# Retention's state update and output in a hybrid decoder step: two products of 256 and 128 columns in place of three of 128

## The chip, the cores and the metric

The kernel runs on one core of one Trainium2 chip. The metric is the device time of one execution in microseconds (us), given as the median of the runs.

## The reference

One decoder layer is computed for a prompt of 2048 tokens and for 8 sequences of 8 new tokens. It has two branches behind one input projection `z = h @ w_in`: multi-scale retention (4 heads of 128) and multi-head latent attention. The change touches retention for the prompt, which runs over chunks of 128 tokens:

```
a      = (q @ k.T) * decay                       # per head, 128 x 128, lower triangle
o      = a @ v + (q @ state) * q_decay
state  = gamma**128 * state + (k * k_decay).T @ v
o      = o / sqrt(mean(o**2) + eps) * silu(gate)  # per head
```

The rest of the layer (attention over the prompt and over a paged cache, the branch projections, the merge, the last norm) isn't touched.

## The kernel before

Every float32 product is made of three: each operand is split into a high half and a low half (high = the value rounded to the type that TensorE multiplies in one pass, low = what is left), and `three` (lines 62 to 67) adds high x high, high x low and low x high in PSUM. The low x low product is left out. Line 65 is the first, line 66 the one with the moving operand's low half, line 67 the one with the stationary operand's low half; all products of the kernel that are made in this way carry these lines.

The function `front` is the first stage. It runs the input projection (42 column tiles of w_in, in 4 sections of 512 prompt tokens; the first section carries the 64 new tokens too) and threads the work of the prompt tiles of 128 tokens through it. Its loop counts slots g. In a slot each engine first does its part of the projection and then, through `each_tile`, the step k of a tile, from k=-9 to 11. On TensorE a slot of the last three sections is 12 products of 512 columns (half a column tile of w_in), and one of the first section 24 products of 288. Tiles start ten slots apart, in the second half of each section; in these texts the prompt tiles are numbered 0 to 15, four to a section, and every even step k falls in an even slot. The order of the instructions in each engine's list is the order written in the code; what crosses engines is a semaphore wait, `done(engine, name, tile)`.

The steps that matter here:

- Weights of the projection: SyncE loads a column tile of w_in (L322) in an odd slot, ScalarE makes its high half (L610) and VectorE its low half (L818) at the start of the next even slot, ahead of the tile's step, and TensorE uses them one slot pair later.
- SyncE's list has the next tile's k=-8 in the slot of this tile's k=2: six loads (L373 to L379) that wait, among others, until VectorE has rotated q (semaphore qr), because the tables' buffer is in use until then. Behind them come two gathers and then the weight load L322.
- k=1: TensorE makes q into banks B2 and B3, ScalarE scales it into `qs` (qe), VectorE rotates it (qr).
- k=4: TensorE makes k.T @ v for four heads into bank B4 (semaphore st). VectorE adds it to the state (L914, semaphore s1) and multiplies with gamma (L916, s2).
- k=5: TensorE turns the eight heads of q (L1137) into B2 and B3; ScalarE and VectorE split them (qth, qtl).
- k=6: TensorE makes the output in B1: per head three products with a and v and three with q and the old state. ScalarE copies it (oe), squares it from PSUM (osq) and makes the state's high half; VectorE sums the squares (L931) and GpSimd makes the power (L553) and the state's low half.
- k=7: TensorE makes the keys of the latent attention into B0 and the values into B4. The values wait for s1, because B4 held the state's product. VectorE multiplies the output with the norm (L937, semaphore on).
- k=8: TensorE turns the output (L1161), which waits for on.

The banks B0 to B4 of PSUM are shared by all steps, so who may write which bank is part of the order.

Of the kernel before, what the change touches and what calls it, by code (L numbers as in the profile page):

```python
# [109 lines left out]
def front(nc, T):  # L110
# [46 lines left out]
    with ExitStack() as ctx:  # L157
        sb, ps, sem = kit(nc, ctx)

        def pair(name, shape):  # L160
# [23 lines left out]
        cos, sin, cs = sb("m_cos", [P, P]), sb("m_sin", [P, P]), sb("m_cs", [P, ROPE])  # L184
        zg = sb("m_zg", [P, RH, P])
        qk_hi, qk_lo = pair("m_qk", [P, 2 * RH, P])
        v_hi, v_lo = pair("m_v", [P, RH, RD])
        kt_hi, kt_lo = pair("m_kt", [P, RH, P])
        kn_hi, kn_lo = kt_hi, kt_lo
        a_hi, a_lo = pair("m_a", [P, RH, P])  # L190
# [11 lines left out]
        qt_hi, qt_lo = pair("m_qt", [P, NH, P])  # L202
        ss_hi, ss_lo = (t[:, NH // 2:NH] for t in (qt_hi, qt_lo))
        qd_hi, qd_lo = (t[0:QD, 0:NH // 2].rearrange("p a (b t) -> p (a b) t", b=2) for t in (qt_hi, qt_lo))
        st, (st_hi, st_lo) = sb("m_s", [P, RH, RD]), pair("m_s", [P, RH, RD])
        ct_hi, ct_lo = pair("m_ct", [P, KC, P])
        pe_hi, pe_lo = pair("m_pe", [ROPE, P])
        vs = sb("m_vs", [P, NH, 2 * VD], F32R)
# [16 lines left out]
        x_in, d_in = [sem(f"a_x_in{t}") for t in range(PER)], sem("a_d_in")  # L225
        w_in, z_st = [sem(f"a_w_in{u}") for u in range(2)], [sem(f"a_z_st{j}") for j in range(3)]
        names = ("rotc rots rota rotd qkh qkl vt vh vl kt kth ktl at amk ah al o oe osq red hm hr on ot rog roh rol "
                 "st s1 s2 sh sl csq csr cgh cgl kv csum stats cr cn k1 ke q qe r1 qr qt qth qtl ct cth ctl kn knh knl "
                 "vv vvh vvl").split()
        S = {x: sem("m_" + x) for x in names}  # L230
        zin_qk, zin_c, zin_g = (sem("m_zin_" + x) for x in "qk c g".split())
# [5 lines left out]
            "s_high s_low s_cross s_up s_new s_own s_whole vm_h vm_l sums spread").split())  # L237
        block = ctx.enter_context(nc.Block())

        only_prompt = "st s1 s2 sh sl ct cth ctl kn knh knl vv vvh vvl red ot o".split()  # L240

        def done(eng, name, e):

# [28 lines left out]

        def turned_rows(x):
            return bk[NOPE:QD, B2 + x, 0:4 * NS].rearrange("p (h b t) -> p h b t", b=DEC_B, t=DEC_T)

        def z_at(e):

# [309 lines left out]
        def _(a):  # L587
# [48 lines left out]
            def tile(e, k):  # L636
# [24 lines left out]
                elif k == 1:  # L661
                    done(a, "kt", e)
                    if n:
                        a.wait_ge(st_k, 64 * n)
                    if e == SAMPLE + 1:
                        a.wait_ge(s_up, UNITS)
                    if sample:
                        for h in range(RH):
                            i = a.activation(kt_hi[0:w, h], grid(B4)[0:w, h], ACT.Copy, scale=GAMMA[h] ** DEC_T)
                        i.then_inc(S["kth"], 1)  # L670
                    else:
                        copy(kt_hi[:], grid(B4), "kth")
                    done(a, "q", e)
                    done(a, "cr", e)
                    done(a, "qt", e - 1)
                    for x in range(2):
                        i = a.activation(qs[0:w, 4 * x:4 * x + 4], bk[0:w, B2 + x, 0:4 * QD].rearrange("p (h d) -> p h d", d=QD),
                                         ACT.Copy, scale=rstd[0:w, 1:2])
                    i.then_inc(S["qe"], 1)
                elif k == 2:  # L680
                    done(a, "amk", e)
                    if e:
                        a.wait_ge(st_ro, 32 * e)
                    copy(a_hi[0:w, :, 0:w], am[0:w, :, 0:w], "ah")
                elif k == 3 and not sample:
                    done(a, "ct", e)
                    done(a, "kn", e - 1)
                    done(a, "vv", e - 1)
                    if n:
                        a.wait_ge(st_p, 32 * n)  # L690
                    a.activation(pe_hi[:], bk[0:ROPE, B1, KL:KL + P], ACT.Copy)
                    copy(ct_hi[:], bk[:, B1, 0:KL].rearrange("p (c t) -> p c t", c=KC), "cth")
                elif k == 5:
                    done(a, "qt", e)
                    if e:
                        a.wait_ge(st_q, 32 * e)
                    if e == SAMPLE + 1:
                        a.wait_ge(s_cross, UNITS)
                        a.wait_ge(st_r, 32)
                    if e == LQ_TILE:  # L700
                        a.wait_ge(lq_st, 16 * KC)
                    for x in range(2):
                        out = qd_hi[0:NOPE] if sample else qt_hi[0:QD]
                        rows = slice(0, NOPE if sample else QD)
                        i = a.activation(out[:, 4 * x:4 * x + 4], bk[rows, B2 + x, 0:4 * w].rearrange("p (h t) -> p h t", t=w), ACT.Copy)
                        if sample:
                            i = a.activation(by_seq(qd_hi)[:, 4 * x:4 * x + 4], turned_rows(x), ACT.Copy)
                    i.then_inc(S["qth"], 1)
                elif k == 6 and not sample:
                    done(a, "o", e)  # L710
                    done(a, "ot", e - 1)
                    done(a, "on", e - 1)
                    copy(os[:], grid(B1), "oe")
                    done(a, "al", e)
                    a.activation(osq[:], grid(B1), ACT.Square).then_inc(S["osq"], 1)
                    done(a, "s2", e)
                    copy(st_hi[:], st[:], "sh")
                elif k == 7 and not sample:
                    done(a, "kn", e)
                    copy(kn_hi[:], grid(B0), "knh")  # L720
                    done(a, "vv", e)
                    if n:
                        a.wait_ge(st_v, 16 * n)
                    if e == SAMPLE + 1:
                        a.wait_ge(s_up, UNITS)
                    copy(vs[:, :, 0:VD], bk[:, B4, :].rearrange("p (h d) -> p h d", d=VD), "vvh")
                elif k == (28 if sample else 8):
                    done(a, "rog", e)
                    copy(ro_hi[:, :, 0:w], zg[:, :, 0:w], "roh")
# [57 lines left out]
        def _(v):  # L787
# [55 lines left out]
            def tile(e, k):  # L843
# [65 lines left out]
                elif k == 4 and not sample:  # L909
                    done(v, "st", e)  # L910
                    done(v, "sl", e - 1)
                    if e == 0:
                        v.wait_ge(memset, 5)
                    v.tensor_tensor(st[:], st[:], grid(B4), ALU.add).then_inc(S["s1"], 1)  # L914
                    done(v, "s1", e)
                    v.tensor_tensor(st[:], st[:], bc(gam[:].rearrange("p (a b) -> p a b", b=1), P, RH, RD), ALU.mult).then_inc(S["s2"], 1)  # L916
                elif k == 5:
# [8 lines left out]
                                                by_seq(qd_hi)[:, 4 * x:4 * x + 4].bitcast(F32), ALU.subtract)  # L926
                    i.then_inc(S["qtl"], 1)
                elif k == 6 and not sample:
                    done(v, "osq", e)
                    done(v, "hm", e - 1)  # L930
                    v.tensor_reduce(hs[:], osq[:], AX.X, ALU.add).then_inc(S["red"], 1)  # L931
# [3 lines left out]
                elif k == 7 and not sample:  # L935
                    done(v, "hr", e)
                    v.tensor_tensor(os[:], os[:], bc(hr[:].rearrange("p (a b) -> p a b", b=1), P, RH, RD), ALU.mult).then_inc(S["on"], 1)  # L937
                    done(v, "knh", e)
                    low(kn_lo[:], grid(B0), kn_hi[:], "knl")
                    done(v, "vvh", e)  # L940
                    low(vs[:, :, VD:2 * VD], bk[:, B4, :].rearrange("p (h d) -> p h d", d=VD), vs[:, :, 0:VD], "vvl")
                elif k == 8 and not sample:
                    done(v, "ot", e)
                    v.wait_ge(zin_g, 16 * (e + 1))
                    v.tensor_tensor(zg[:], grid(B1), zg[:], ALU.mult).then_inc(S["rog"], 1)
# [83 lines left out]
        def _(p):  # L1029
# [13 lines left out]
            def project(g):  # L1043
# [16 lines left out]
                for k in range(NKT) if s == 0 else range(4 * h, 4 * h + 4):  # L1060
# [8 lines left out]
                    if c == NC - 1 and s + 1 < SEC:  # L1069
                        if s == 0 and h == 1 or s:  # L1070
                            if k:
                                turn(s + 1, k - 1)
                            if k == NKT - 1:
                                turn(s + 1, k)

            def tile(e, k):
                w, sample = width(e), e == SAMPLE
                if k == 0:
                    p.wait_ge(zin_c, 48 * (e + 1))
                    done(p, "knl", e - 1)  # L1080
                    done(p, "amk", e - 1)
                    if e == SAMPLE + 1:
                        p.wait_ge(s_whole, 1)
                    if e == LQ_TILE:
# [43 lines left out]
                    p.transpose(bk[0:ROPE, B1, KL:KL + P], ke[:], ident[:]).then_inc(S["ct"], 1)  # L1128
                elif k == 4 and not sample:
                    done(p, "ktl", e)  # L1130
                    for h in range(RH):
                        i = three(p, bk[:, B4, h * RD:(h + 1) * RD], kt_hi[:, h], kt_lo[:, h], v_hi[:, h], v_lo[:, h], True, True)
                    i.then_inc(S["st"], 1)
                elif k == 5:
                    done(p, "qr", e)
                    for h in range(NH):
                        i = p.transpose(bk[0:QD, B2 + h // 4, (h % 4) * w:(h % 4 + 1) * w], qs[0:w, h], ident[0:w, 0:w])  # L1137
                    i.then_inc(S["qt"], 1)
                elif k == 6 and not sample:
# [1 line left out]
                    done(p, "ctl", e)  # L1141
                    done(p, "sl", e - 1)
                    for h in range(RH):
                        out = bk[:, B1, h * RD:(h + 1) * RD]
                        three(p, out, a_hi[:, h], a_lo[:, h], v_hi[:, h], v_lo[:, h], True, False)
                        i = three(p, out, qk_hi[:, h], qk_lo[:, h], st_hi[:, h], st_lo[:, h], False, True)
                    i.then_inc(S["o"], 1)
                elif k == 7 and not sample:
                    for a in range(NH // 2):
                        for c in range(KC):  # L1150
                            i = three(p, bk[:, B0, a * P:(a + 1) * P], uk_hi[:, c, a * P:(a + 1) * P], uk_lo[:, c, a * P:(a + 1) * P],
                                      ct_hi[:, c], ct_lo[:, c], c == 0, c == KC - 1)
                    i.then_inc(S["kn"], 1)
                    done(p, "s1", e)
                    for c in range(KC):
                        i = three(p, bk[:, B4, :], ct_hi[:, c], ct_lo[:, c], uv_hi[:, c], uv_lo[:, c], c == 0, c == KC - 1)
                    i.then_inc(S["vv"], 1)
# [1237 lines left out]
```

## Time and profile before

| | |
|---|---|
| median of 3 runs | 2503.46 us (2502.97 to 2506.39) |
| the profiled execution's own time | 2504.78 us |
| its span, first to last instruction | 2503.0 us |
| TensorE busy | 2398.6 us, 96% of the span |
| VectorE, ScalarE, GpSimd busy | 1400.0, 1085.6, 634.7 us |
| granted TensorE clock, mean | 0.979 of full speed |

Busy time is a share of the span; matmuls are pipelined and their ends are modelled, so that the distance between two starts says more about TensorE's pace than the length of one. In a row of the order of time, the bracket at the end is the time that the engine stood idle before the instruction and what ended it. The windows view gives, for a stretch in us from the start of the span, the busy time of each engine with the number of instructions, and the granted clock (1.00 is 2.4 GHz, 0.50 is 1.2 GHz).

### The profile page before, as it was taken

Reading aid. Unit: us, or ns where it says so; the run is one execution under the profiler, and the core shown is the slowest. Engines: PE = TensorE matmul, PEld = TensorE weight load, DVE = VectorE, ACT = ScalarE, POOL = GpSimd, SP = SyncE. Lnnn points to the kernel's source line nnn. Section 1 sums busy time; section 2 is a strip of 40 time slices with the busy share of each in tenths; the row PEclk is TensorE's granted clock in tenths of the full one; section 3 lists DMA queues with packets and bytes.
Section 4 is the critical chain, followed back from the end, with each engine's and each line's share of the span. In section 5 each row is a group of like instructions: output and inputs, shape, how many; then the busy total and the mean of one; then the engine's idle time right before and its main releaser. Section 6 shows DMA issues by size and latency. Waiting matters only on the chain. (4 is left out here: it accounts for less than half of the span.)

```text
span 2503.0 us, 41799 instructions
## 1 busy us (share of the span) xinstructions
PE 2398.6 (96%) x14842; PEld 2127.8 (85%) x14842; DVE 1400.0 (56%) x2551; ACT 1085.6 (43%) x2282; POOL 634.7 (25%) x532
## 2 busy tenths in 40 slices
PE   6999999999999999999997999899999998899998
PEld 6999987778877888788886888789999998789887
DVE  4335544345543555435455999778888885333342
ACT  3223432134331343313335777568888884111111
POOL 0023312124300333003322767622000011323222
PEclk9999999999999999999998999889999999899999
DMA  6678876678777788666756444254334423665651
GB/s 201 193 183 222 215 196 180 188 193 240 211 227 193 197 234 218 202 166 166 197 162 206 152 153 155 64 156 121 87 97 108 108 72 96 167 192 147 165 180 58
DMA packets 495889, 417.19 MB, mean 167 GB/s; under 512 B 56129, under 2 KB 447042, under 8 KB 488514
## 3 DMA queue, kind: packets, MB, share of 16 engines
q1 hardware_dynamic: 475186, 391.17, 56.7%
q10 hardware_dynamic: 18768, 17.04, 2.2%
q0 software_dynamic: 1728, 6.29, 0.8%
q8 instruction: 120, 1.97, 0.3%
q14 instruction: 87, 0.71, 0.1%
HBM read 307.65 MB, written 144.49 MB: 181 GB/s over the span
## 5 line engine op out<-in xcount | busy, mean ns | idle before, releaser
L65 PE MATMUL a_bank<-a_h_hi,a_w_hi 128*128 128x512 f32 (+3 forms) x1680 | 607.6, 362 | 14.0 <-DVE a_w_lo L818 8.8
L67 PE MATMUL a_bank<-a_h_hi,a_w_lo 128*128 128x512 f32 (+3 forms) x1680 | 595.3, 354 | 0.0
L66 PE MATMUL a_bank<-a_h_lo,a_w_hi 128*128 128x512 f32 (+3 forms) x1680 | 594.8, 354 | 0.0
L610 ACT ACTIVATE a_w_hi<-a_w_raw 128x1024 fp32r<-128x1024 f32 x168 | 175.3, 1043 | 444.4 <-PE a_bank L67 266.0
L65 PEld LDWEIGHTS a_bank<-a_h_hi,a_w_hi 128*128 128x128 f32 (+1 forms) x1680 | 314.7, 187 | 61.5 <-DVE a_w_lo L818 13.2
L67 PEld LDWEIGHTS a_bank<-a_h_hi,a_w_lo 128*128 128x128 f32 (+1 forms) x1680 | 314.2, 187 | 44.2
L66 PEld LDWEIGHTS a_bank<-a_h_lo,a_w_hi 128*128 128x128 f32 (+1 forms) x1680 | 315.1, 188 | 38.6
L818 DVE TENSOR_TENSOR a_w_lo<-a_w_raw,a_w_hi 128x1024 fp32r<-128x1024 f32 x168 | 220.0, 1310 | 203.2 <-ACT a_w_hi L610 202.9
L1916 DVE TENSOR_TENSOR t_pt<-t_bank,t_pt 128x512 fp32r<-128x512 f32 (+3 forms) x320 | 188.8, 606 | 32.1 <-ACT t_pt L1854 28.2
L1868 ACT ACTIVATE t_prob<-t_bank,t_nm 128x512 f32<-128x512 f32 (+3 forms) x320 | 195.6, 623 | 14.8 <-DVE t_nm L1936 12.3
L1854 ACT ACTIVATE t_pt<-t_bank 128x512 fp32r<-128x512 f32 (+3 forms) x320 | 162.5, 538 | 33.5 <-PE t_bank L2013 28.0
L1391 POOL TENSOR_TENSOR p_nat<-p_lat,p_nat 128x1024 fp32r<-128x1024 f32 x64 | 152.7, 2389 | 63.1 <-DVE p_nat L1504 35.5
L2013 PE MATMUL t_bank<-k_ident,t_prob 128*128 128x128 f32 x1088 | 162.5, 274 | 2.8 <-DVE t_pt L1916 1.6
L831 DVE COPY a_zo<-a_bank 128x512 f32<-128x512 f32 (+2 forms) x90 | 53.7, 596 | 198.4 <-PE a_bank L67 198.4
L527 POOL TENSOR_TENSOR m_zs<-m_zs,m_sin 128x1024 f32<-128x1024 f32 (+1 forms) x17 | 39.6, 2327 | 405.3 <-DMA m_cs<-in_cs_pe 405.3
L2013 PEld LDWEIGHTS t_bank<-k_ident,t_prob 128*128 128x128 f32 x1088 | 127.0, 141 | 15.1 <-issue 6.7
L1931 DVE TENSOR_REDUCE t_mx<-t_bank 128x1 f32<-128x512 f32 x192 | 131.4, 684 | 12.3 <-PE t_bank L67 10.6
L2267 DVE TENSOR_TENSOR y_mm<-y_bank,y_mg 128x512 f32<-128x512 f32 (+1 forms) x64 | 45.1, 707 | 102.9 <-POOL y_m_lo L2206 54.8
L2225 ACT ACTIVATE y_m_hi<-y_mm 128x256 fp32r<-128x256 f32 (+1 forms) x64 | 27.2, 425 | 156.1 <-POOL y_mm L2204 156.1
L1655 PE MATMUL p_bank<-p_nat,p_pt 128*128 128x256 f32 x528 | 83.6, 302 | 5.4 <-POOL p_nat L1391 5.3
L2028 PE MATMUL t_bank<-t_pt,t_vt 128*128 128x256 f32 x544 | 84.4, 291 | 0.0
L1495 DVE TENSOR_TENSOR p_lt<-p_bank,p_lt 128x512 fp32r<-128x512 f32 x144 | 83.6, 619 | 1.4 <-ACT p_lt L1420 1.2
(374 smaller groups left out, 5415.6 us busy)
## 6 DMA issues: line engine op xcount, KB each, us to landing
a_w_raw<-in_w_in SPq DMA_DIRECT2D x164, 512.0 KB, 4.6
between_zT<-a_zo SPq DMA_DIRECT2D x164, 256.0 KB, 3.9
between_LAT<-in_lat_pool SPq DMA_DIRECT2D x256, 128.0 KB, 2.7
p_lat<-between_LAT SPq DMA_DIRECT2D x64, 512.0 KB, 3.2
y_mg<-between_zT SPq DMA_DIRECT2D x112, 128.0 KB, 2.3
a_x<-in_x_prompt SPq DMA_DIRECT2D x16, 512.0 KB, 5.7
m_zt<-between_zT SPq DMA_DIRECT2D x16, 512.0 KB, 4.7
m_zs<-between_zT SPq DMA_DIRECT2D x32, 256.0 KB, 5.7
```

The lines of the kernel that those rows point to most:

```text
L65: pe.matmul(out, lh, rh, start=start, stop=False)
L66: pe.matmul(out, lh, rl, start=False, stop=False)
L67: return pe.matmul(out, ll, rh, start=False, stop=stop)
L610: a.activation(w_hi[:, i % 2, :, 0:m], w_raw[:, i % 2, :, 0:m], ACT.Copy).then_inc(w_his, 1)
L818: v.tensor_tensor(w_lo[:, i % 2, :, 0:m], w_raw[:, i % 2, :, 0:m], w_hi[:, i % 2, :, 0:m].bitcast(F32), ALU.subtract).then_inc(w_los, 1)
L1391: g.tensor_tensor(nat[t % 3][1][0:rows, 0:n], src, nat[t % 3][0][0:rows, 0:n].bitcast(F32), ALU.subtract).then_inc(S["nl"], 1)
L1854: a.activation(pt[:, c % 4, 0:n, 0], bk[:, 5 + c % 2, 0:n * P].rearrange("p (m q) -> p m q", q=P), ACT.Copy).then_inc(S["hi"], 1)
L1868: a.activation(prob[:, s, j, 0:n], bk[:, j, 0:n], ACT.Exp, bias=nm[:, s, e:e + 1], accum_out=total[:, h, t, first_k // G:first_k // G + 1] ...
L1916: v.tensor_tensor(pt[:, c % 4, 0:n, 1], bk[:, 5 + c % 2, 0:n * P].rearrange("p (m q) -> p m q", q=P), pt[:, c % 4, 0:n, 0].bitcast(F32), A ...
L1931: v.tensor_reduce(mx[:, s, j:j + 1], bk[:, j, 0:n * P], AX.X, ALU.max).then_inc(S["mxs"], 1)
L2013: i = p.transpose(bk[:, 5 + c % 2, m * P:(m + 1) * P], prob[:, g % 2, j, m * P:(m + 1) * P], ident[:])
L2028: i = p.matmul(bk[:, 7, 2 * P * e:2 * P * (e + 1)], vt[u][:, k0 + m], pt[:, c % 4, m].rearrange("p x q -> p (x q)"), start=(k0 + m == 0), ...
```

## The change

The high and low halves of v and of the split state are put side by side in one buffer each, so that one product with the stationary operand's high half takes both as a moving operand of 256 columns. A second product of 128 columns adds the stationary low half x the moving high half into the first 128 columns. The two column halves of the result are added by VectorE. State and output then take two banks instead of one: the state's product goes to B2 and B3, the output to B0 and B1, and the keys of k=7 to B2. The state is added in two steps (semaphores s0 and s1); the output is copied by ScalarE (oh), completed by VectorE (oe) and squared from SBUF. The wait for s1 moves from the values of k=7 to the turn of q at k=5; new waits of TensorE are qe at k=4, qtl at k=7 and oe at the next tile's k=0.

```diff
         qk_hi, qk_lo = pair("m_qk", [P, 2 * RH, P])
-        v_hi, v_lo = pair("m_v", [P, RH, RD])
+        v_both, s_both = sb("m_v", [P, 2, RH, RD], F32R), sb("m_s_split", [P, 2, RH, RD], F32R)
+        (v_hi, v_lo), (st_hi, st_lo) = ((t[:, 0], t[:, 1]) for t in (v_both, s_both))
         kt_hi, kt_lo = pair("m_kt", [P, RH, P])
...
         qd_hi, qd_lo = (t[0:QD, 0:NH // 2].rearrange("p a (b t) -> p (a b) t", b=2) for t in (qt_hi, qt_lo))
-        st, (st_hi, st_lo) = sb("m_s", [P, RH, RD]), pair("m_s", [P, RH, RD])
+        st = sb("m_s", [P, RH, RD])
         ct_hi, ct_lo = pair("m_ct", [P, KC, P])
...
         names = ("rotc rots rota rotd qkh qkl vt vh vl kt kth ktl at amk ah al o oe osq red hm hr on ot rog roh rol "
-                 "st s1 s2 sh sl csq csr cgh cgl kv csum stats cr cn k1 ke q qe r1 qr qt qth qtl ct cth ctl kn knh knl "
+                 "oh st s0 s1 s2 sh sl csq csr cgh cgl kv csum stats cr cn k1 ke q qe r1 qr qt qth qtl ct cth ctl kn knh knl "
                  "vv vvh vvl").split()
...
-        only_prompt = "st s1 s2 sh sl ct cth ctl kn knh knl vv vvh vvl red ot o".split()
+        only_prompt = "oh st s0 s1 s2 sh sl ct cth ctl kn knh knl vv vvh vvl red ot o".split()
...
             return bk[NOPE:QD, B2 + x, 0:4 * NS].rearrange("p (h b t) -> p h b t", b=DEC_B, t=DEC_T)
+
+        def part(k, x):
+
+            return bk[:, k:k + 2].rearrange("p b (h x d) -> p (b h) x d", h=2, x=2)[:, :, x]
...
                     done(a, "on", e - 1)
-                    copy(os[:], grid(B1), "oe")
+                    copy(os[:], part(B0, 0), "oh")
+                    done(a, "oe", e)
                     done(a, "al", e)
-                    a.activation(osq[:], grid(B1), ACT.Square).then_inc(S["osq"], 1)
+                    a.activation(osq[:], os[:], ACT.Square).then_inc(S["osq"], 1)
                     done(a, "s2", e)
...
                     done(a, "kn", e)
-                    copy(kn_hi[:], grid(B0), "knh")
+                    copy(kn_hi[:], grid(B2), "knh")
                     done(a, "vv", e)
...
                         v.wait_ge(memset, 5)
-                    v.tensor_tensor(st[:], st[:], grid(B4), ALU.add).then_inc(S["s1"], 1)
+                    v.tensor_tensor(st[:], st[:], part(B2, 0), ALU.add).then_inc(S["s0"], 1)
+                    done(v, "s0", e)
+                    v.tensor_tensor(st[:], st[:], part(B2, 1), ALU.add).then_inc(S["s1"], 1)
                     done(v, "s1", e)
...
                 elif k == 6 and not sample:
+                    done(v, "oh", e)
+                    v.tensor_tensor(os[:], os[:], part(B0, 1), ALU.add).then_inc(S["oe"], 1)
                     done(v, "osq", e)
...
                     done(v, "knh", e)
-                    low(kn_lo[:], grid(B0), kn_hi[:], "knl")
+                    low(kn_lo[:], grid(B2), kn_hi[:], "knl")
                     done(v, "vvh", e)
...
+            def both(out, lh, ll, r, start, stop):
+
+                p.matmul(out.rearrange("p (x d) -> p x d", x=2), lh, r, start=start, stop=False)
+                return p.matmul(out[:, 0:RD], ll, r[:, 0], start=False, stop=stop)
+
             def tile(e, k):
...
                     done(p, "amk", e - 1)
+                    done(p, "oe", e - 1)
                     if e == SAMPLE + 1:
...
                     done(p, "ktl", e)
+                    done(p, "qe", e)
                     for h in range(RH):
-                        i = three(p, bk[:, B4, h * RD:(h + 1) * RD], kt_hi[:, h], kt_lo[:, h], v_hi[:, h], v_lo[:, h], True, True)
+                        i = both(bk[:, B2 + h // 2, h % 2 * 2 * RD:(h % 2 + 1) * 2 * RD], kt_hi[:, h], kt_lo[:, h], v_both[:, :, h], True, True)
                     i.then_inc(S["st"], 1)
...
                     done(p, "qr", e)
+                    if not sample:
+                        done(p, "s1", e)
                     for h in range(NH):
...
                     for h in range(RH):
-                        out = bk[:, B1, h * RD:(h + 1) * RD]
-                        three(p, out, a_hi[:, h], a_lo[:, h], v_hi[:, h], v_lo[:, h], True, False)
-                        i = three(p, out, qk_hi[:, h], qk_lo[:, h], st_hi[:, h], st_lo[:, h], False, True)
+                        out = bk[:, B0 + h // 2, h % 2 * 2 * RD:(h % 2 + 1) * 2 * RD]
+                        both(out, a_hi[:, h], a_lo[:, h], v_both[:, :, h], True, False)
+                        i = both(out, qk_hi[:, h], qk_lo[:, h], s_both[:, :, h], False, True)
                     i.then_inc(S["o"], 1)
                 elif k == 7 and not sample:
+                    done(p, "qtl", e)
                     for a in range(NH // 2):
                         for c in range(KC):
-                            i = three(p, bk[:, B0, a * P:(a + 1) * P], uk_hi[:, c, a * P:(a + 1) * P], uk_lo[:, c, a * P:(a + 1) * P],
+                            i = three(p, bk[:, B2, a * P:(a + 1) * P], uk_hi[:, c, a * P:(a + 1) * P], uk_lo[:, c, a * P:(a + 1) * P],
                                       ct_hi[:, c], ct_lo[:, c], c == 0, c == KC - 1)
                     i.then_inc(S["kn"], 1)
-                    done(p, "s1", e)
                     for c in range(KC):
```

## Rows read from the trace of the kernel before

**Rows 1.** Windows view, second section: span, busy time (instructions) by engine, TensorE's clock, DMA.
```profile
480.00:700.00 220.00, 214.26 (x1139) 181.58 (x1138) 109.84 (x163) 81.02 (x133) 66.35 (x42) 0.99 0.79 213
```

**Rows 2.** Order of time, TensorE, state step of tile 5: start us, length us, engine, line, tensors.
```profile
590.18 0.27 PE L67 MATMUL a_bank<-m_v_hi,m_kt_lo 128*128 128x128 f32 x1
...
591.18 0.27 PE L67 MATMUL a_bank<-m_v_hi,m_kt_lo 128*128 128x128 f32 x1
```

**Rows 3.** Order of time, TensorE, branch products of the last stage, 11 starts apart.
```profile
2169.79 0.28 PE L65 MATMUL y_bank<-y_ro_hi,y_wr_hi 128*128 128x256 f32 x1
...
2171.07 0.28 PE L67 MATMUL y_bank<-y_ro_hi,y_wr_lo 128*128 128x256 f32 x1
```

**Rows 4.** Order of time around tile 5, steps k=4 and k=5: SyncE, TensorE, VectorE.
```profile
582.81 0.38 SPq L373 DMA_DIRECT2D m_zt<-between_zT  x1
...
588.49 0.57 SPq L322 DMA_DIRECT2D a_w_raw<-in_w_in  x1
...
594.08 1.03 PE L1137 MATMUL a_bank<-a_ident,m_qs 128*96 128x128 f32 x8
...
594.25 1.22 DVE L818 TENSOR_TENSOR a_w_lo<-a_w_raw,a_w_hi 128x1024 fp32r<-128x1024 f32 x1 [5.63 <-ACT a_w_hi L610]
...
595.39 0.68 DVE L914 TENSOR_TENSOR m_s<-m_s,a_bank 128x512 f32<-128x512 f32 x1
...
595.53 0.50 PE L65 MATMUL a_bank<-a_h_hi,a_w_hi 128*128 128x512 f32 x1 [0.41 <-DVE a_w_lo L818]
...
596.10 0.69 DVE L916 TENSOR_TENSOR m_s<-m_s,m_gam 128x512 f32<-128x512 f32 x1
```

**Rows 5.** Order of time, the same steps of tiles 1, 4 and 7.
```profile
233.67 0.68 DVE L914 TENSOR_TENSOR m_s<-m_s,a_bank 128x512 f32<-128x512 f32 x1
...
234.30 1.03 PE L1137 MATMUL a_bank<-a_ident,m_qs 128*96 128x128 f32 x8
...
235.09 0.38 PE L65 MATMUL a_bank<-a_h_hi,a_w_hi 128*128 128x288 f32 x1
...
551.42 0.50 PE L65 MATMUL a_bank<-a_h_hi,a_w_hi 128*128 128x512 f32 x1 [0.16 <-DVE a_w_lo L818]
...
551.89 0.68 DVE L914 TENSOR_TENSOR m_s<-m_s,a_bank 128x512 f32<-128x512 f32 x1
...
681.34 0.69 DVE L914 TENSOR_TENSOR m_s<-m_s,a_bank 128x512 f32<-128x512 f32 x1 [1.31 <-PE a_bank L67]
```

**Rows 6.** Order of time, tile 5: group norm's product, and its reader at k=8.
```profile
605.25 2.87 DVE L937 TENSOR_TENSOR m_os<-m_os,m_hr 128x512 f32<-128x512 f32 x1 [0.90 <-POOL m_hr L553]
...
610.66 0.60 PE L1161 MATMUL a_bank<-a_ident,m_os 128*128 128x128 f32 x4
```

**Rows 7.** Order of time, TensorE, two products behind a gap.
```profile
524.20 0.50 PE L65 MATMUL a_bank<-a_h_hi,a_w_hi 128*128 128x512 f32 x1 [2.83 <-DVE a_w_lo L818]
...
832.77 0.80 PE L65 MATMUL a_bank<-a_h_hi,a_w_hi 128*128 128x512 f32 x1 [2.31 <-DVE a_w_lo L818]
```

**Rows 8.** Windows view, TensorE alone: length, busy (instructions), granted clock, DMA share, GB/s.
```profile
524.00:526.00 2.00, 1.80 (x7) 0.85 0.97 302
526.00:528.00 2.00, 2.00 (x6) 0.50 0.40 137
528.00:530.00 2.00, 2.00 (x12) 0.79 0.49 85
...
832.00:834.00 2.00, 1.23 (x3) 0.65 0.72 214
834.00:836.00 2.00, 2.00 (x6) 0.50 0.54 197
...
1020.00:1022.00 2.00, 0.34 (x5) 1.00 0.65 192
1022.00:1024.00 2.00, 2.00 (x9) 1.00 0.99 280
```

## The prediction

> **What bounds the kernel now.** I read the page first, then the busy time by stage, then the order of time around one tile. TensorE is the engine that sets the end: in the stage that the diff touches it works in 214.26 of 220 us [rows 1], so there a product taken from TensorE's queue is time saved, and a wait put into that queue is time lost. It is the stage in which the 16 prompt tiles are threaded through the input projection: one slot is a projection half (12 products of 512 columns) and then one step k of a tile. The second thing to see is who is late. VectorE runs its list in order, and in an even slot the split of the next weight tile (L818) stands ahead of the tile's step. At k=4 that L818 sits idle for 5.63 us until ScalarE has split a weight tile that has only just landed, so the state's add (L914) begins at 595.39, while TensorE had finished the state products about 4 us earlier and at 594.08 was already turning q at k=5 [rows 2, 4]. Before, nobody minded: only the value product of k=7 waited for that add.
>
> **What the change removes.** In each of 4 heads x 16 tiles there is one group of three products for the state and there are two for the output: 192 groups. Nine starts in a row within a run of 128-column products take 591.18 - 590.18 = 1.00 us, 0.111 each [rows 2]. No row shows such a group with 256 columns beside a 128-column one. The nearest are 256-column products of the same type in the last stage: 11 starts in 2171.07 - 2169.79 = 1.28 us, 0.116 each [rows 3]. So three at 0.111 = 0.333 become 0.116 + 0.111 = 0.227, and 0.106 is saved. From below, a pair can't be expected under two 0.111 steps (saving 0.111); from above, with both at the 256-column step, the saving is 0.101. I take 0.106, since both members keep the step of their own row: 192 x 0.106 = 20.4 us, of which 4 x 0.106 = 0.42 a tile lies in the state step (6.8 in all) and 0.85 a tile in the output step (13.6).
>
> The Trainium skill, "TensorE: Matmul & The Clock Gate", section "Back-to-back issue gap", gives a warm product N/2.4 + 2.5 ns. By it three narrow products cost 3 x 55.8 = 167 ns and the pair 109.2 + 55.8 = 165, so the change would save 0.5 us in the whole kernel. The rows of this case differ, 111 ns at 128 columns, and they decide. What that rule would do is the last rival.
>
> **What it adds, VectorE and ScalarE.** A second state add and an output add, 0.68 us each by L914. Two adds in a row end 0.71 + 0.68 after the first begins (L914 to L916 shows the 0.71); about 0.06 more until TensorE sees it, as from the end of L818 (594.25 + 1.22) to the product at 595.53 [rows 4]. So s1 is seen 1.45 us after the first add begins. That the new add reads runs of 128 from two banks I cost at nothing; the same row bounds it from below, and L937 (2.87 us for as many elements, while GpSimd works) from above [rows 6]. At k=6 ScalarE now waits for the output add before its square, which makes the norm about 0.9 us later. Cover: L937 ends at 608.12 and its reader, the turn of k=8, begins at 610.66 [rows 6]; 2.5 us hide it, and without them it would cost 0.9 x 16 = 14 us. New waits of TensorE on qe (k=4), qtl (k=7) and oe (k=0) cost nothing: their writers are done several slots earlier. VectorE has the room: at L818 it idles 5.63 us [rows 4].
>
> **What it moves, and that is the price.** The state products now land in B2 and B3, where q is turned at k=5, so the turn waits for s1, and behind it in TensorE's queue stands everything. When does the first add begin? It hangs on a chain that TensorE's saving doesn't shorten: SyncE issues the next tile's six loads (from 582.81) as soon as q is rotated, then two gathers, then the weight load at 588.49; L818 begins at 594.25 and the add behind it [rows 4]. The saved 0.42 of the state step lies inside that chain and is swallowed.
>
> For a tile of this kind the turn starts at add + 1.45, the next projection 0.79 later (234.30 to 235.09) [rows 5]. Against the old start of that projection:
> Tile 5: 595.39 + 1.45 + 0.79 - 595.53 = +2.10 (here the old kernel also waited a little, for L818) [rows 4].
> Tile 4, first of its section: 551.89 + 2.24 - 551.42 = +2.71 [rows 5].
> Tile 1 of the first section, whose slots are longer: 233.67 + 2.24 - 235.09 = +0.82 [rows 5].
> Tile 7, last of its section, has no next tile's loads in the chain: its add waits for TensorE itself (1.31 idle, 681.34), so nothing is lost and the 0.42 is kept [rows 5].
> The pattern repeats in each section of four tiles: three that lose, one like tile 7. The first section counts as three of tile 1's kind, the others as one of tile 4's and two of tile 5's each. Sum: 3 x 0.82 + 3 x (2.71 + 2 x 2.10) = 23.2 us lost in 12 tiles, 4 x 0.42 = 1.7 kept in the other four, 13.6 kept in the output step. Net +7.9 us.
>
> **And the clock.** With its products ending 0.42 earlier, TensorE would stand idle at k=5 of tile 5 from about 593.8 to 596.84: 3.0 us, 3.4 in tile 4 (553.34 against about 550.0, the same way), and about 1.1 in section 0. The trace shows what gaps of that size do. After 2.83 us of idleness [rows 7] the granted clock was 0.85, 0.50 and 0.79 in the next three stretches of 2 us (0.50 is the 1.2 GHz level): 0.30 + 1.00 + 0.42 = 1.7 us lost. After 2.31 us [rows 7] it was 0.65 and then 0.50, which cost 0.35 x 1.23 + 1.00 = 1.4 us of work. After a stretch with 1.66 us idle it stayed at 1.00 [rows 8]. So I count nine falls, in sections 1 to 3, at 1.5 us, between the two: 13.5 us. Gaps near 1.1 us with the turns behind them I take for too short; the bounds are no fall at all (0) and twelve at 1.7 (20.4).
>
> **Sum.** +7.9 + 13.5 = +21.4 us on the profiled execution's own 2504.78 (span 2503.0) gives 2526.2. That execution lies 1.3 us above the median of the runs, 2503.46, so the median forecast is 2525 us, 0.9% slower.
>
> **The rivals.**
> Stall without a fall of the clock: +7.9, so 2511.4 in the median. For it: the gaps are cut short by 0.8 us of turns; against it, both rows with gaps over 2.3 us show a fall.
> Faster: the second add is hidden. One place decides, the weight load ahead of L914. The saving of 20.4 us is eaten at a mean stall of 20.4/12 = 1.70 us over TensorE's new pace; my rows give (23.2 + 12 x 0.42)/12 = 2.35. If the weight tile landed 0.65 us earlier in all twelve tiles the change would break even, and if 2.4 us earlier, it would give the whole 20.4: 2483 us. For it: the load takes long enough (issued 588.49, used from 594.25 on) for less traffic to shorten it. Against it: nothing in the diff touches a transfer or the order of SyncE's queue.
> No change that can be measured (within 0.2%, 5.0 us): that same balance, stalls of some 1.7 us and no fall of the clock.
> The saving isn't there (the product rate is that of N/2.4): 23.2 lost, nothing kept, +13.5 for the clock: 2540. Against it: rows 2, measured in this very step.
>
> **Chances and range.** Stall with the clock's fall 0.55, its own range 2516 to 2534 (from 2503.46 + 7.9 with three falls to twelve at 1.7 and a few tenths on each add); stall alone 0.20; balance 0.11; faster 0.09; no saving, or worse, 0.05. The forecast is that of the first. Faster by over 0.2%: 0.09; within 0.2%: 0.13 (the balance and the low edge of the stall alone); slower: 0.78. The range leaves out the faster case, the low half of the balance and the worst case: 2504 to 2535.
>
> **What would show it.** The groups of products with m_kt, m_a and m_qk come as 256- and 128-column products, a pair every 0.22 to 0.23 us. The turn L1137 shows idle time put down to VectorE's second state add, about 3 us in nine tiles, 1 in three, none in four, some 28 to 32 us in all. The granted clock in the slot after it is 0.5 for some 2 to 3 us. VectorE's first state add still begins 12 to 13 us after SyncE's first load of the next tile (582.81 to 595.39). The square at k=6 comes about 0.7 us later after the output copy, with no wait at the turn of k=8. I am wrong if the first add begins much earlier than that after SyncE's load, if the pair takes 0.33 us, or if the clock stays at 1.00 behind a 3 us gap.

## The result, and the profile after

The changed kernel takes 2520.68 us, the median of 4 runs (2519.66 to 2523.68), beside 2503.22 for the kernel before (2499.52 to 2506.39): a ratio of 1.0071, 95% interval 1.0057 to 1.0085. That is 17.5 us slower, where 21.5 were forecast. The profiled execution took 2519.66 us, with a span of 2517.9.

The windows view of the stretch of [rows 1], now of the changed kernel. TensorE is busy for 9.3 us less, and its mean clock is lower.

```profile
480.00:700.00 220.00, 204.92 (x1046) 172.66 (x1045) 110.05 (x166) 78.97 (x129) 63.21 (x39) 0.97 0.75 204
```

The view of waits, TensorE up to 1340 us (line waited at, releaser: us in all, times, longest). Three of its rows in the changed kernel:

```profile
PE a_bank L1156 <- DVE m_s L922: 30.8, 12, 3.8
...
PE a_bank L65 <- DVE a_w_lo L824: 7.3, 4, 4.1
...
PE a_bank L1108 <- DVE m_csr L863: 3.0, 3, 1.4
```

And the two that answer to the last two in the kernel before; the first had none:

```profile
PE a_bank L65 <- DVE a_w_lo L818: 8.8, 10, 2.8
...
PE a_bank L1092 <- DVE m_csr L857: 3.0, 3, 1.4
```

So there is one new wait, the turn of q (now L1156) on VectorE's second state add (L922), 30.8 us in twelve of the 16 tiles, and only 1.5 us of the older wait for weights went into it (how much of that older wait there is differs by execution: a second one of each kernel has 9.8 us before and 5.0 after). The order of time around tile 5 of the changed kernel answers to [rows 4]; the last row is tile 7's turn:

```profile
589.21 0.38 SPq L378 DMA_DIRECT2D m_zt<-between_zT  x1
...
594.43 0.57 SPq L327 DMA_DIRECT2D a_w_raw<-in_w_in  x1
...
598.93 1.06 ACT L615 ACTIVATE a_w_hi<-a_w_raw 128x1024 fp32r<-128x1024 f32 x1 [4.56 <-DMA a_w_raw<-in_w_in]
...
600.03 1.23 DVE L824 TENSOR_TENSOR a_w_lo<-a_w_raw,a_w_hi 128x1024 fp32r<-128x1024 f32 x1 [5.01 <-ACT a_w_hi L615]
...
601.17 0.68 DVE L920 TENSOR_TENSOR m_s<-m_s,a_bank 128x512 f32<-128x512 f32 x1
601.89 0.69 DVE L922 TENSOR_TENSOR m_s<-m_s,a_bank 128x512 f32<-128x512 f32 x1
...
602.72 1.05 PE L1156 MATMUL a_bank<-a_ident,m_qs 128*96 128x128 f32 x8 [2.50 <-DVE m_s L922]
...
691.79 1.03 PE L1156 MATMUL a_bank<-a_ident,m_qs 128*96 128x128 f32 x8
```

Read it downwards: the load of the next tile, the weight load behind it in SyncE's queue, ScalarE's high half, which waits for that load to land, VectorE's split, idle for 5.01 us until the high half is there, the two adds, and the turn 1.55 us after the first add begins. TensorE stood idle for 2.50 us. Tile 7's turn has no wait, since its add isn't behind such a load.

The pairs themselves are as quick as costed (state step of the same tile, order of time): 256-column products start 0.24 and 0.23 us apart, each with its 128-column partner in between.

```profile
596.58 0.34 PE L1088 MATMUL a_bank<-m_v,m_kt_hi 128*128 128x256 f32 x1
...
596.82 0.33 PE L1088 MATMUL a_bank<-m_v,m_kt_hi 128*128 128x256 f32 x1
...
597.05 0.33 PE L1088 MATMUL a_bank<-m_v,m_kt_hi 128*128 128x256 f32 x1
```

By the formula that the prediction took from the Trainium skill ("TensorE: Matmul & The Clock Gate", "Back-to-back issue gap") such a pair is estimated at 165 ns; the rows show 230 to 240. The same section of the Trainium skill calls that formula the gap of an isolated product and says that it under-counts at few columns.

Last, the clock: TensorE alone in the 8 us from the turn on (columns as in [rows 8]), tiles 4, 5, 8, 9, 12 and 13 of the changed kernel.

```profile
555.35:563.35 8.00, 8.00 (x36) 0.66 0.68 177
...
602.72:610.72 8.00, 8.00 (x47) 1.00 0.72 192
...
866.26:874.26 8.00, 8.00 (x47) 1.00 0.60 162
...
911.49:919.49 8.00, 8.00 (x41) 0.79 0.64 164
...
1179.14:1187.14 8.00, 8.00 (x41) 0.82 0.70 186
...
1225.36:1233.36 8.00, 8.00 (x41) 0.79 0.96 265
```

Behind the gaps of the nine turns (2.26 to 3.76 us) the clock fell four times, in tiles 4, 9, 12 and 13: 8 x (0.34 + 0.21 + 0.18 + 0.21) = 7.5 us. Behind the other five, tile 8's gap of 3.48 us among them, it stayed at 1.00. The turn of tile 8, in the order of time:

```profile
866.26 1.05 PE L1156 MATMUL a_bank<-a_ident,m_qs 128*96 128x128 f32 x8 [3.48 <-DVE m_s L922]
```

**The account, tile by tile.** From the end of q's products (k=1) to the output's first turn (k=8), after minus before by the order of time: tiles 0 to 2 +0.29, +0.23, +0.36; tiles 4 to 6 +4.77, +0.73, +1.16; 8 to 10 +2.29, +3.13, +1.46; 12 to 14 +3.17, +2.30, +1.14; the last of each four -1.25 to -1.27. The sum is +21.0 in twelve tiles and -5.0 in four. Outside these steps the two executions differ by +0.9 us up to the end of tile 15 and by -2.0 behind it, which gives the span's +14.9. That +0.9 is a sum of larger pieces of both signs, +3.9 between tiles 3 and 4 and -2.6 between tiles 7 and 8 among them, where the weight waits and the falls of two single executions differ; in the changed kernel's second execution (e12_after_again) the first of these pieces is -4.5.

### The profile page after: what moved, and what is told of

Same layout as the page of the kernel before. It is cut to its first block and busy times, and to the rows that moved or that the text cites. A ratio compares the mean times of both kernels' runs of the same rounds, so it can differ in the third digit from the quotient of the medians.

```text
span 2517.9 us, 41509 instructions
## 1 busy us (share of the span) xinstructions
PE 2385.0 (95%) x14650; PEld 2112.4 (84%) x14650; DVE 1424.1 (57%) x2583; ACT 1088.2 (43%) x2282; POOL 634.9 (25%) x532
## 5 line engine op out<-in xcount | busy, mean ns | idle before, releaser
L558 POOL TENSOR_TENSOR m_hr<-m_hm,a_half 128x4 f32<-128x4 f32 (+1 forms) x17 | 27.2, 1599 | 226.9 <-DVE m_hm L944 206.1
```

## The experiments

Each time stands against runs of the kernel before on the same chip: 2503.86 (25 runs) for e1_banks, e2_wait_s2, e4_order and e8_output, 2501.35 (11) for e3_wait_s1, e6_busy, e9_state and e10_fill, 2502.05 (11) for e11_fill2 and the three repeats.

**The wait alone, without the products (e2_wait_s2, e3_wait_s1).** The kernel before, its turn waiting for the multiplication by gamma (s2), or for the single add (s1):

```diff
                     done(p, "qr", e)
+                    if not sample:
+                        done(p, "s2", e)      # e3_wait_s1: "s1"
```

> The kernel before with one wait more: the turn of q at k=5 waits for the state's product with gamma (L916), which ends when the second add ends in the changed kernel. All products stay as they were. Theory A: the price of the wait alone: 24 us of later projections in twelve tiles and, as in the changed kernel's profile, some 7 us of the lower clock: 2503 + 31 = 2534 us. If the waiting were mostly hidden by what comes behind it, under 2515.

> The kernel before with one wait more: the turn of q waits for the (single) state add s1; every product is as before, nothing is saved. Theory (the wait at the turn is the loss): the same wait for s2 summed to 28.2 us in twelve tiles, and s1 comes one multiplication of about 0.7 us earlier, so some 20 us of waits in twelve tiles, little of it given back, and a few clock falls of about 1.7 us each: 2518 to 2533 us, against 2503.9. Rival (the cost of the change lies in the 256-column products or the second add, and waiting at the turn is hidden): within 5 us of 2503.9.

Measured: 2540.48 (2531.31 to 2549.32), ratio 1.0132 (1.0097 to 1.0167), and 2522.67 (2521.08 to 2527.84), ratio 1.0092 (1.0077 to 1.0107). The waits of e2_wait_s2, then of e3_wait_s1:

```profile
PE a_bank L1139 <- DVE m_s L916: 28.2, 12, 3.5
```

```profile
PE a_bank L1139 <- DVE m_s L914: 18.6, 9, 2.6
```

The wait is enough to make the kernel slower, with no product changed; without the second add it vanishes in three tiles of the first section. In e2_wait_s2 the clock fell after eight of its nine longer turn gaps (2.10 to 3.52 us), which is how the changed kernel had been forecast.

**No wait at the turn, by other banks (e1_banks).** The state goes to B0 and B1, which are free at k=4, and TensorE meets s1 only at k=6:

```diff
-                    v.tensor_tensor(st[:], st[:], part(B2, 0), ALU.add).then_inc(S["s0"], 1)
+                    v.tensor_tensor(st[:], st[:], part(B0, 0), ALU.add).then_inc(S["s0"], 1)
...
-                    done(p, "qe", e)
+                    done(p, "amk", e)
+                    done(p, "ctl", e)
...
-                        i = both(bk[:, B2 + h // 2, h % 2 * 2 * RD:(h % 2 + 1) * 2 * RD], kt_hi[:, h], kt_lo[:, h], v_both[:, :, h], True, True)
+                        i = both(bk[:, B0 + h // 2, h % 2 * 2 * RD:(h % 2 + 1) * 2 * RD], kt_hi[:, h], kt_lo[:, h], v_both[:, :, h], True, True)
...
-                    if not sample:
-                        done(p, "s1", e)
...
                     done(p, "sl", e - 1)
+                    done(p, "s1", e)
```

> The changed kernel with the state's product in banks B0 and B1 instead of B2 and B3, so that the turn of q at k=5 no longer waits for the state's second add; the output at k=6, a slot pair later, waits for it instead. Theory A (the cost is the wait in front of the turn, the saving of the wide product is real): the waits at the turn, 30.8 us in the changed kernel, are gone and no other takes their place; of the 20.4 us that the products save, some 3.4 are swallowed in the eight tiles where the projection behind the turn waits for its weights anyway: 2503 - 17 = 2486 us. Rival B (the pair of products costs TensorE more than its rows say, so that little is saved): 2500 to 2505. Rival C (the two further VectorE adds cost the time wherever their waits stand): 2510 or more.

**No wait, by another order (e4_order).** Banks and waits as changed, but VectorE does the two adds and the multiplication ahead of the weight's split:

```diff
+                each_tile(g, early)
                 if g % 2 == 0 and g // 2 + 1 < NC * SEC:
                     low_w(g // 2 + 1)
```

> The changed kernel with VectorE's three state instructions of k=4 moved ahead of the split of the next weight tile in its list; banks and TensorE's waits stay as changed. Theory A in its sharper form (the add is late only because it is queued behind a split that waits for a weight load): the first add begins within 0.1 us of the last state product in all 16 tiles, the turn no longer waits, and the time is that of the kernel with other banks, 2486 us within 4. If instead VectorE is late for want of time, the turn still waits and the time stays above 2505.

Measured: 2494.56 (2484.56 to 2499.25, 10 runs), ratio 0.9961 (0.9946 to 0.9976), and 2492.57 (2482.41 to 2499.77, 10 runs), ratio 0.9955 (0.9937 to 0.9974). In both the turn's row is gone from the waits, and in e4_order the first add begins 0.04 us after the last state product in all 16 tiles. So the same products and adds make the kernel faster once nothing queues behind them. But both got 9 to 11 us where 17 were expected. The tiles' steps did give them: in the same account e1_banks (its profiled execution, 2490.61 us, lies 4 us under its median) stands at -19.3 us. It had lost 6.3 of these again by the end of tile 15, and the place is between the tiles. TensorE's first product behind the wait for csr in tile 7's step k=0, in e1_banks, and its clock from there on:

```profile
652.63 0.44 PE L1108 MATMUL a_bank<-a_ident,m_zt 128*128 128x128 f32 x2 [1.43 <-DVE m_csr L863]
```

```profile
652.63:654.63 2.00, 2.00 (x9) 0.87 0.86 256
654.63:656.63 2.00, 2.00 (x6) 0.50 0.54 147
656.63:658.63 2.00, 2.00 (x9) 0.77 0.86 190
```

The same two views of this place in the kernel before:

```profile
662.60 0.44 PE L1092 MATMUL a_bank<-a_ident,m_zt 128*128 128x128 f32 x2 [1.43 <-DVE m_csr L857]
```

```profile
662.60:664.60 2.00, 2.00 (x10) 1.00 0.99 293
664.60:666.60 2.00, 2.00 (x10) 1.00 0.48 65
666.60:668.60 2.00, 2.00 (x15) 1.00 1.01 308
```

The same gap, to 0.01 us; 2 x (0.13 + 0.50 + 0.23) = 1.7 us of clock lost in one and none in the other. There are four such gaps (tiles 7 and 11, 1.42 to 1.43 us; the starts of sections 2 and 3, counted from 0, 1.65 to 1.66 us), and e1_banks shows a fall behind all four, the kernel before behind none. A fifth gap of this kind, the start of section 1, is the other way round: behind it e1_banks kept 1.00, and the kernel before fell:

```profile
365.31 0.76 PE L65 MATMUL a_bank<-a_h_hi,a_w_hi 128*128 128x512 f32 x1 [1.66 <-DVE a_h_lo L812]
```

```profile
365.31:370.31 5.00, 5.00 (x16) 0.69 0.76 219
```

The 6.3 us are not clock alone. Ahead of tile 0 and between tiles 3 and 4 e1_banks was 2.5 us quicker, and against that stands, beside the four falls, a small new wait: in e1_banks TensorE also waits 0.4 us for csr in tiles 5, 9 and 13, where the kernel before doesn't (its row of this wait stands above, 3.0 us in 3 times). Each of these tiles begins 0.75 us later for it, 2.2 us in all:

```profile
PE a_bank L1108 <- DVE m_csr L863: 4.2, 6, 1.4
```

**One part alone (e8_output, e9_state).** The output step changed and the state step as before, and the reverse (with its wait at the turn).

> The output's part of the change alone: the state's products as before the change, three of 128 columns into B4, one add, and the wait for it at k=7. Theory A: 128 groups save 0.106 us each, 13.6 us, and no wait is added on TensorE's path: 2503 - 13.6 = 2489.6 us. Rival B (less saved by the wide product): above 2497. Rival C (the extra add and ScalarE's wait at k=6 reach TensorE by the turn of k=8): above 2500, with idle time in front of that turn.

> The changed kernel with its output part undone: state update in 256 columns with both adds and the wait at the turn, output as before in three products of 128. Theory: this part holds the whole stall and its clock falls and saves only 6.8 us, so it is slower than the whole change by what the output part saves (7.3 us measured for that part alone, 13.6 by its own 16 tiles): 2528 to 2535 us. Rival (the two parts cost alike, the output part's second add stalls TensorE too): 2503 to 2513 us.

Measured: 2496.55 (2492.02 to 2503.85, 10 runs), ratio 0.9971 (0.9955 to 0.9986); and 2530.35 (2525.43 to 2536.92), ratio 1.0128 (1.0113 to 1.0144), with the whole wait:

```profile
PE a_bank L1153 <- DVE m_s L921: 27.8, 12, 3.6
```

The output's part is a gain of 7.3 us; the state's part is the loss. In the account e8_output's steps stand at -11.0 us, with -0.83 to -0.85 in each tile of the first section and in the last of each four. In e8_output too the clock fell behind three of the four gaps between tiles, and the waits for the weight split came to 11.6 us (8.8 before): 3 x 1.7 + 2.8 is more than the 6.3 us that are missing from 13.6.

**TensorE kept busy through the stall (e6_busy).** The changed kernel, with ten products whose results nobody reads, ahead of the wait in the nine tiles of the longer gaps:

```diff
+                    done(p, "amk", e)
...
+                        n = prompt(e)
+                        if n // PER and n % PER < PER - 1:
+                            for _ in range(10):
+                                p.matmul(bk[:, B0, :], h_hi[:, 0, 0:P], h_hi[:, 0, 0:ST], start=True, stop=True)
                         done(p, "s1", e)
```

> The changed kernel with ten idle products of 512 columns (2.26 us at the full clock) issued before the wait at the turn in the nine tiles where the wait is 2.3 us or longer; their results go to a bank that is written anew. Theory (the stall's second price is the lower clock after it): waits fall to under 1.5 us each, the granted clock stays at 1.00 after all nine turns, and the time falls by the four falls' 7 us, to 2513 us (2510 to 2516). Rival (the clock falls for another reason, or costs nothing on the path): 2520.7 us or more.

Measured: 2515.83 (2512.01 to 2520.60, 6 runs), ratio 1.0065 (1.0052 to 1.0078). Tile 5's turn and the waits:

```profile
590.42 2.43 PE L1158 MATMUL a_bank<-a_h_hi 128*128 128x512 f32 x10
593.29 1.08 PE L1161 MATMUL a_bank<-a_ident,m_qs 128*96 128x128 f32 x8 [0.44 <-DVE m_s L922]
```

```profile
PE a_bank L1161 <- DVE m_s L922: 9.3, 9, 1.6
```

Behind none of the nine turns did the clock fall, and the tiles' account went from +16.0 to +8.0 us. So the falls belong to the idle time, and they cost about what the windows gave. The time on the chip doesn't settle it: its interval overlaps the changed kernel's. In this profile three of the four gaps between tiles brought falls, where the changed kernel's first profile has one.

**The gaps between tiles filled as well (e10_fill, e11_fill2).** e1_banks with such products at its four gaps between tiles and at the start of section 1; then (the lines with `c == 21`) also ahead of one late weight in sections 1 and 2:

```diff
+                    if s in (1, 2) and c == 21:      # e11_fill2 alone
+                        fill(bk[:, q % 3, :].rearrange("p (a b) -> p a b", b=P), h_hi[:, 0, 0:ST].rearrange("p (a b) -> p a b", b=P), 8)
...
                         if s and c == 0:
...
+                            fill(bk[:, B0, :].rearrange("p (a b) -> p a b", b=P), w_hi[:, u, 0:4, :], 7)
                             p.wait_ge(h_los, NKT * (s + 1) + NKT)
...
+                    last[0] = e
+                    if prompt(e) in (7, 11):
+                        fill(bk[:, B1, :].rearrange("p (a b) -> p a b", b=P), h_hi[:, 0, 0:ST].rearrange("p (a b) -> p a b", b=P), 6)
                     done(p, "csr", e)
```

> The kernel e1_banks (state product in B0 and B1, no wait at the turn) with idle products of 512 columns put where TensorE waits at a section's start (seven, before the wait for h_lo of 1.66 us) and in tiles 7 and 11 (six, before the wait for csr of 1.43 us). Theory: e1_banks gave back 6 us of its saving in clock falls after just these gaps (0.50 after 652.63, 704.96, 960.50 and 1012.73), after which the kernel before kept 1.00 in its profile; with them filled, 2488.5 us (2485 to 2491) against e1_banks' 2494.6. Rival (the saving is lost in waits for late weights, whatever the clock): 2494.6 us or more.

> e10_fill with eight more idle products of 512 columns (1.81 us) ahead of the wait for the weight split in the one chunk of the second and of the third section where TensorE waited 2.98 and 2.04 us (clock 0.50 after 520.00 and after 823.95). Theory: these two falls go as well, 3 us: 2485 us (2482 to 2488) against e10_fill's 2488.2. Rival (these two gaps are set by the weight's arrival, and a faster TensorE waits for the next weight instead): 2488 us, the clock at 1.00 after both but as much more waiting behind them.

Measured: 2488.19 (2484.03 to 2489.69, 5 runs), ratio 0.9947 (0.9934 to 0.9960), and 2484.51 (2481.39 to 2492.12, 6 runs), ratio 0.9936 (0.9923 to 0.9948). The gap ahead of tile 7 in e10_fill:

```profile
654.82 1.63 PE L1056 MATMUL a_bank<-a_h_hi 128*128 128x512 f32 x6
656.50 0.44 PE L1121 MATMUL a_bank<-a_ident,m_zt 128*128 128x128 f32 x2
```

```profile
656.50:658.50 2.00, 2.00 (x10) 1.00 0.88 270
658.50:660.50 2.00, 2.00 (x10) 1.00 0.58 171
```

No fall is left at the four gaps. In e11_fill2 the two waits for weights shrank as well (one is shown), and between 480 and 1300 us the clock never left 1.00:

```profile
513.10 1.97 PE L1056 MATMUL a_bank<-a_h_hi 128*128 128x512 f32 x8
515.83 0.50 PE L65 MATMUL a_bank<-a_h_hi,a_w_hi 128*128 128x512 f32 x1 [0.75 <-DVE a_w_lo L824]
```

```profile
515.83:517.83 2.00, 2.00 (x9) 1.00 0.94 305
```

e11_fill2 is 17.5 us faster than the kernel before, but not by the products alone: the fills also take away falls that the kernel before has itself, behind 365.31 and behind the two late weights of [rows 7]. In the account its steps stand at -15.7 us (waits of 1.6 and 1.4 us for two other weights lie in them), and another 5.0 us come from outside the steps up to the end of tile 15. How fast the kernel before is with its own gaps filled was not run. Against the kernel before, the whole interval of each of e1_banks, e10_fill and e11_fill2 lies below 1; between neighbours of that row the intervals overlap, and there only the profiles tell.

**Three kernels once more, unedited (e12_after_again, e13_before_again, e14_banks_again),** one execution each.

> The changed kernel once more, unedited, for a second profile. If a fall of the clock belongs to its gap, the falls come again after the turns at the same four tiles (4, 9, 12, 13) and at no others. If the same gap brings a fall in one execution and none in the next, other tiles of the nine show them; the turn waits themselves stay at 30.8 us in twelve tiles within 2 us.

> The kernel before once more, unedited. Its gaps of 1.43, 1.66, 1.42 and 1.66 us at 662.60, 714.64, 969.97 and 1021.99 were followed by no fall. If a fall belongs to its gap, none is seen there again; if not, one or more of the four show a granted clock of 0.50 behind them here.

> e1_banks once more, unedited. Its gaps of the same four lengths (1.43, 1.66, 1.42, 1.65 us) were all followed by a fall. If these falls are set by the kernel, all four come again; if they are chance, fewer than four come.

Measured: 2511.73, 2505.23 and 2492.33 us. The changed kernel's second profile has 28.6 us of waits at the turn in twelve tiles (2.2 less; within 2 was expected), and falls in tiles 4, 8, 9 and 12 (the first profile: 4, 9, 12, 13). Tile 8 of it, against 1.00 behind 3.48 us above:

```profile
857.69 1.91 PE L1156 MATMUL a_bank<-a_ident,m_qs 128*96 128x128 f32 x8 [3.14 <-DVE m_s L922]
```

```profile
857.69:865.69 8.00, 8.00 (x41) 0.82 0.63 162
```

Here the gap was shorter, 3.14 us, and the turn behind it took 1.91 us in place of 1.05. Of the four gaps between tiles, the first and second profile show falls behind: 0 and 0 (kernel before), 1 and 2 (changed), 4 and 3 (e1_banks). A fall is thus not fixed to a gap; still, e1_banks has more of them than the kernel before, behind gaps of the same lengths. With the start of section 1 counted in, it is 1 and 0, 2 and 3, 4 and 3. The changed kernel's 2511.73 lies 8 us under the lowest of its first four runs; in its profile the weight wait of section 1 was 2.08 us with no fall, where the first profile had 4.07 us and a fall. It is 9.7 us above the kernel before's 2502.05, so the changed kernel's price differs by execution: slower each time, by 10 to 20 us.

## Why the prediction was right, and which term was off

- **The products.** A pair at 0.227 us: the rows show 0.23 to 0.24. Of 0.42 and 0.85 us a tile, 0.41 to 0.43 (e9_state, in the four tiles without a wait) and 0.83 to 0.85 (e8_output, in the eight tiles named above) came. The rival in which nothing is saved is out, by the faster kernels too.
- **The adds.** Two state adds at 0.68 and 0.69 us, first add to turn 1.55 (1.45 forecast); reading two banks in runs of 128 costs nothing that shows. The turn at k=8 never waited for the later norm, so that cover held.
- **Where the wait falls.** The twelve tiles named have it and the four named don't. Gaps of 2.26 to 3.76 us in nine (mean 2.97; 3.0 and 3.4 were forecast) and of 1.29 to 1.43 in three (1.1). Tile 5's first add began 11.96 us after SyncE's load (12.58 before): the chain through the weight load set it, and the saved time in the state step was swallowed. e4_order and e1_banks show it from the other side: with the add moved ahead of the split, or the turn freed from the add, the wait is gone.
- **Its price.** From the account: 21.0 in twelve tiles, plus the output's 12 x 0.84 that is netted in it, less 7.5 us of clock, is 23.6 us of stall; 23.2 were forecast.
- **The clock, the step that was mis-sized.** "So I count nine falls, in sections 1 to 3, at 1.5 us": 13.5 us. Four came, 7.5 us in all, and the sign for being wrong that the prediction named, a clock at 1.00 behind a 3 us gap, is there in tile 8. Two falls behind two gaps were too few rows to make a rule of, and the row that was shown for a 1.66 us gap without a fall had a counterpart in the same trace, the fall behind 365.31. The price of one was about right (1.4 to 1.7 us, 2.7 in tile 4); how many come is not fixed: four in each of two profiles, in different tiles, and behind the same nine turns four in e3_wait_s1, five in e9_state and eight in e2_wait_s2. On the profiled executions 21.4 us were forecast and 14.9 came: 6.0 too many in this term, 0.4 too few in the stall, 0.2 too much saved in the output, and 1.1 that lie outside the tiles. That these last come out so small is luck, since their pieces differ by several us from execution to execution; and 2511.73 us, the second execution, is the time that the rival without falls gave (2511.4), though its profile has four falls. It is the profiles, not the time, that tell these two apart.
- **The rivals.** The faster case had its place right (the add behind the split of a late weight) but the weight came no earlier, so nothing hid the add. What was shown to turn the sign is another order or other banks; an earlier weight load was not tried. What its 2483 us left out is that TensorE's remaining gaps, unchanged in length, may bring falls; only e11_fill2, which fills them, comes near it, and with help from falls that the kernel before has too.

What stays open is why the four gaps between tiles bring falls in e1_banks and, in two profiles, never in the kernel before. The quicker products alone are not it: e2_wait_s2, which has none of them, shows three. e3_wait_s1, which has none either, and e9_state, which has the state's, show no fall there; e4_order, e6_busy and e8_output show three each.

## What to carry to other kernels

A cheaper product on the engine that sets the end is worth its saving only if what it adds elsewhere lies on no wait of that engine: find what stands ahead of the new instruction in its own queue (here a split that waits for a weight), and who shares the bank it reads. The bank, or VectorE's order, decided the sign: the same products and adds lose 17 us with the turn of q behind a late add and win 9 to 11 without that wait. And when such a gain comes out at half, look at the granted clock behind gaps that the change didn't touch, and for small new waits elsewhere.

## What the hardware showed

- The granted clock fell to 0.50 (the 1.2 GHz level) behind some gaps and not behind others as long: none behind 3.48 us (changed kernel, tile 8), a fall behind 1.43 us (e1_banks), none behind the same 1.43 us in the kernel before. Behind the turns most falls cost 1.4 to 1.7 us in the 8 us that were looked at, and a longer one 2.7 (tile 4).
- Products with no use, put into a gap, held the clock: no fall behind the nine turns of e6_busy and the filled gaps of e10_fill.
- VectorE's add from two banks in runs of 128 took as long (0.69 us) as from one in a row (0.68).
